# A two-layer hybrid decoder trunk: a shorter routing choice, token gathers over four PSUM banks and a second home for part of the gate weights

## The chip, the core and the metric

The kernel runs on one core of a Trainium2 chip. The metric is the device time of one execution in microseconds (us), the median of the runs. Below, PE is TensorE, DVE is VectorE, ACT is ScalarE, POOL is GpSimd, and SP is SyncE, which issues nearly all loads of weights.

## What is computed

Two layers act on 256 tokens of width 1024, and a last RMSNorm follows. Each layer has a mixing half (one input projection, then chunked gating, dilated attention and retention side by side, then an output projection) and a mixture of 16 experts, of which each token uses two:

```python
h = rms_norm(x, norm1)
z = h @ w_in                       # split among gating, attention, retention
x = x + concat(A, B, C) @ w_out
t = rms_norm(x, norm2)
g_logits = t @ router_g + router_gb            # 4 groups
g_idx = argmax(g_logits); g_w = softmax(g_logits)[g_idx]
e_logits = (t @ router_e + router_eb)[g_idx]   # 4 experts of that group
top_v, top_i = top_k(e_logits, 2)
top_w = softmax(top_v) * g_w
for e in range(16):                # per token only its two experts count
    he = silu(t @ w_gate[e]) * (t @ w_up[e])
    y += combine[:, e] * (he @ w_down[e])
x = x + y
```

Everything is float32. The expert weights of a layer are 16 x 3 matrices of 1024 x 512, about 100 MB.

## The kernel before, in words

All is written by hand in five engine programs that meet through semaphores; each engine, and SP's list of loads, runs strictly in the written order.

**Mixing half.** Six pieces of `w_in` and two of `w_out` are loaded by SP (`load_piece`), split into a rounded and a remainder part by ACT (`split_hi`, L547) and DVE (`split_lo`, L1161), and multiplied on PE (L749). The mixing tables (`logc`, `decay`, `cos`, `sin`, `swap`, in this order in the tile `const`, 2048 columns together) are loaded once, at the start. DVE scales `logc` into `logq` (L1260, L1261) ahead of the remainder split of the piece ZA.

**Routing.** Token tile 0 and then tile 1 are routed (`route`, L916). For each, `choose` on DVE (L1379 to L1396) makes the group and the two experts: sixteen small instructions, each waiting for the one before (`link`). PE turns the assignment into ranks (L953, L954), DVE turns ranks into the 0/1 matrices `pick` (L1208), and `gather_first` (L975, with eight filler products at L985, `WARM`) collects the tokens of the first eight experts' first half into `xT`.

**Experts.** A layer's experts go in eight pairs, here called items 0 to 7. An item on PE (`item`) is: 32 products with the gate weights, 32 with the up weights (both L1061), a middle part, and 32 with the down weights (L1093). The middle part scatters the item before (L1045), transposes the hidden values (L1073), turns the next item's pick (`turn_pick`, L1015 and L1018) and, in items 1, 3 and 5 (`GATHER_IN`), gathers four experts' tokens (`gather`, L1006). A gather has eight chunks of four products; its outputs alternate between PSUM banks 4 and 5, so chunk c waits (`tokens_ready`) until ACT (L674) or DVE (L1488) has copied chunk c-2 to `xT`.

**Weights.** Each pair's gate, up and down weights are 4.19 MB each. `up_w` and `down_w` have one home each, and the gate weights two (`gate_b` for even items, `gate_a` for odd ones). A home is refilled in two halves, each as soon as PE has used it: `upped`, `downed` and `gated` count the halves used. SP waits for these in a fixed order (`load_halves`, L410 to L421):

```python
load_gate(first + 2, 0)
load_up(first + 1)
load_down(first + 1)
load_up(first + 2)
load_gate(first + 3, 1)
load_down(first + 2)
load_up(first + 3)
load_down(first + 3)
```

and from item 4 on gate, up, down for each item. Ahead of that, `up_w` of item 0 is loaded after the last input projection, `gate_b` after attention, and `down_w` and `gate_a` in two parts as the output projection ends.

The final norm's gain is loaded by POOL into the place of `decay` once the second layer's retention has used it (`final_loaded`).

Of the kernel before, what the change touches and what calls it, by code (L numbers as in the profile page):

```python
# [19 lines left out]
I32 = mybir.dt.int32  # L20
ALU = mybir.AluOpType
# [23 lines left out]
GATHER_IN = {1: (0, 1), GROUP - 1: (1, 0), GROUP + 1: (1, 1)}  # L45
ROUTE = GROUPS + EXPERTS
WARM = 8
# [7 lines left out]
               ("before", P), ("slot", SLOTS), ("prio", EXPERTS), ("causal", P)]  # L55
# [8 lines left out]
def constant_table():  # L64
# [35 lines left out]
    put("prio", np.tile(EXPERTS - np.arange(EXPERTS), (P, 1)))  # L100
# [23 lines left out]
def hybrid_trunk(nc, x_in, norm1, w_in, a_ln_g, a_ln_b, a_ws, a_bs, ret_gn, w_out, norm2, router_g, router_gb,  # L124
                 router_e, router_eb, w_gate, w_up, w_down, final_norm, table, out):
    ctx = ExitStack()
    with ctx:
# [50 lines left out]
        def shared(cols):  # L178
# [18 lines left out]
        ws = sb("ws", [P, 4, P])  # L197
        mix_a = [over("mix_a_hi", [P, 2, SEQ], nc.sbuf_base - 4 * 4 * P)]
        sgate = sb("sgate", [P, T, C_W])
        wsT = sb("wsT", [P, 4, P])  # L200
        mix_a.append(over("mix_a_lo", [P, 2, SEQ], nc.sbuf_base - 4 * 4 * P))
        pick = over("pick", [P, T, 2 * GROUP, SLOTS], nc.sbuf_base - 4 * T * GROUP_SLOTS)
        ln_g = sb("ln_g", [P, A_W])
        ln_b = sb("ln_b", [P, A_W])
        gn_g = sb("gn_g", [P, C_W])
# [20 lines left out]
             [("logit", ROUTE), ("gmax", 1), ("gsh", 4), ("gexp", 4), ("gsum", 1), ("gw", 1), ("geq", 4), ("gp", 1),  # L226
              ("gpen", 4), ("sel", EXPERTS), ("m1", 1), ("eq1", EXPERTS), ("p1", 1), ("oh1", EXPERTS),
              ("sel2", EXPERTS), ("m2", 1), ("eq2", EXPERTS), ("p2", 1), ("oh2", EXPERTS), ("d", 1), ("e", 1),
              ("e1", 1), ("w1", 1), ("w2", 1), ("t1", EXPERTS), ("assign", EXPERTS), ("cw", EXPERTS),
              ("rank", EXPERTS)]}  # L230
        fullest = sb("fullest", [P, 1])
# [17 lines left out]
        mixedT = [scores.rearrange("p j s -> p (j s)")[:, 0:D].rearrange("p (c t) -> p c t", c=DC), work0.rearrange("p (c t) -> p c t", c=DC)]  # L249

# [43 lines left out]
        range_zeroed, last_zeroed = signal("range_zeroed", 1), signal("last_zeroed", 1)  # L294
# [11 lines left out]

        gated, upped, gate_tanh = signal("gated", 2, 8), signal("upped", 2, 8), signal("gate_tanh", 1)
# [6 lines left out]
        VSTEPS = 124  # L314
# [65 lines left out]
        def _(sp):  # L380
            sp.dma_start(x[:], x_in.rearrange("b (t p) d -> p (b t) d", p=P)).then_inc(x_loaded.sem, 16)
            sp.wait_ge(range_zeroed.sem, 1)
            for l in range(DEPTH):
# [21 lines left out]
                def load_halves(dst, src, loaded, used, g, q, back=0, halves=(0, 1), experts=(0, 1)):  # L405


                    for b in halves:
# [7 lines left out]
                        if dst is down_w:  # L416
                            part = slice(2 * b, 2 * b + 2), slice(None)
                        else:
                            part = slice(4 * b, 4 * b + 4), slice(None)
                        for e in experts:  # L420
                            sp.dma_start(dst[:, e, part[0], part[1]], src[bass.ds(q, 1), :, e, part[0], part[1]]  # L421
                                         .rearrange("q p c n -> (q p) c n")).then_inc(loaded[b].sem, 16)

                for j in range(6):
                    load_piece(j, w_in_p[bass.ds(l, 1), :, :, PIECE_COL[j]:PIECE_COL[j] + COLS]
                               .rearrange("l p c n -> (l p) c n"))
                    if l == 0 and j == BK:
                        sp.dma_start(const[:, CONST_FIRST:], table[:, CONST_FIRST:]).then_inc(const_loaded.sem, 16)
                for n in range(2):
                    load_piece(6 + n, w_out_p[bass.ds(l, 1), :, :, n * COLS:(n + 1) * COLS]  # L430
                               .rearrange("l p c n -> (l p) c n"))

                sp.wait_ge(projected.sem, projected.at(l, BV + 1))
# [3 lines left out]
                load_halves(gate_w[0], gate_d, gate_loaded[0], None, None, l * PAIRS)  # L437

                for n in range(2):
# [3 lines left out]
                    load_halves(gate_w[1], gate_d, gate_loaded[1], None, None, l * PAIRS + 1, experts=(1 - n,))  # L443

# [7 lines left out]
                def load_gate(g, o):  # L452
                    load_halves(gate_w[o], gate_d, gate_loaded[o], gated, g, pair(g), 2)
# [15 lines left out]
                with sp.Fori(first + 4, last, 2) as g0:  # L469
                    for o in range(2):  # L470
                        load_gate(g0 + o, o)
                        load_up(g0 + o)
                        load_down(g0 + o)
# [1076 lines left out]
```

## Time and profile before

| what | value |
|---|---|
| median of 3 runs | 709.01 us (708.47 to 709.81) |
| the profiled execution | 711.25 us, its span 709.5 us |
| PE busy | 670.8 us (95% of the span), 3452 products |
| DVE, ACT, POOL busy | 304.1, 192.6, 16.0 us |
| moved by DMA | 240.96 MB, mean 340 GB/s |
| mean granted clock of PE | 0.994 |

The profiled execution took 2.24 us more than the median, and its span is 1.75 us shorter than its time. Times in the views count from the span's start. The first layer's experts run from about 137 to 351 us and the second's from about 482 to 697 us; the second layer's events come some 345.2 us after the first's.

### The profile page before, as it was taken

What the parts mean: (1) busy time and instruction counts of PE and PEld (TensorE: products, weight loads), DVE (VectorE), ACT (ScalarE), POOL (GpSimd) and SP (SyncE); (2) the same over time, 40 slices, a digit from 0 to 9 for tenths busy, and PEclk for the clock granted to TensorE, in tenths of its full rate; (3) what the DMA queues carried; (4) which work ended last, traced back from release to release, by engine and by line L of the source; (5) the groups of instructions that cost most, each with busy time, mean ns of one, the idle gap of its engine ahead of it and who ended that gap; (6) DMA issues with size and microseconds to landing.
All of it is one profiled execution on the core that took longest, in us unless ns stands there. A gap on an engine that the chain in (4) does not pass through costs nothing.

```text
span 709.5 us, 9174 instructions
## 1 busy us (share of the span) xinstructions
PE 670.8 (95%) x3452; PEld 385.0 (54%) x3452; DVE 304.1 (43%) x651; ACT 192.6 (27%) x342; POOL 16.0 (2%) x29
## 2 busy tenths in 40 slices
PE   6999999999999999997999999999999999999884
PEld 5878878633443443542388878784353453453331
DVE  4478986602232221321474888773131331231224
ACT  3457543311101201201154654432111111121102
POOL 3000000200000000000020000000000000000000
PEclk9999999999999999999999999999999999999997
DMA  9984059999999999999986331998999999999981
GB/s 337 325 293 172 1 217 374 382 404 412 424 408 398 421 421 421 421 421 422 399 262 233 121 117 44 424 392 332 423 406 412 384 425 420 421 422 420 421 373 61
DMA packets 46026, 240.96 MB, mean 340 GB/s; under 512 B 3456, under 2 KB 3648, under 8 KB 21280
## 3 DMA queue, kind: packets, MB, share of 16 engines
q1 hardware_dynamic: 44800, 238.21, 83.5%
q0 software_dynamic: 1040, 2.04, 1.3%
q8 instruction: 28, 0.46, 0.3%
q10 hardware_dynamic: 144, 0.13, 0.1%
q14 instruction: 14, 0.11, 0.0%
HBM read 239.32 MB, written 1.05 MB: 339 GB/s over the span
## 4 chain that ended last, share of the span: by engine, by line
PE 86%; DMA 8%; DVE 2%; ACT 2%; issue 1%; DVEq 0%; ACTq 0%; SPq 0%
PE psum L1061 28%; PE psum L749 22%; PE psum L1093 14%; DMA up_w<-in_w_up 7%; PE psum L769 4%; PE psum L1045 4%; PE psum L1006 3%; PE psum L734 1%; ACT xT L674 1%; PE psum L975 1%; PE psum L1073 1%; PE psum L916 1%; DMA x<-in_x 1%; PE psum L1015 1%; PE psum L828 1%
## 5 line engine op out<-in xcount | busy, mean ns | idle before, releaser
L749 PE MATMUL psum<-piece_hi,hT_part 128*128 128x512 f32 x416 | 130.2, 394 | 0.0
L1061 PE MATMUL psum<-up_w,xT 128*64 128x512 f32 x512 | 113.3, 593 | 5.3 <-DMA up_w<-in_w_up 5.3
L1093 PE MATMUL psum<-down_w,scores 128*64 128x512 f32 x512 | 113.5, 595 | 0.6 <-ACT scores L683 0.6
L749 PEld LDWEIGHTS psum<-piece_hi,hT_part 128*128 128x128 f32 x416 | 76.7, 188 | 16.9 <-issue 1.7
L749 PE MATMUL psum<-piece_lo,hT_part 128*128 128x512 f32 x208 | 81.2, 390 | 0.0
L1061 PEld LDWEIGHTS psum<-up_w,xT 128*64 128x64 f32 x512 | 37.7, 137 | 77.0 <-issue 67.9
L1093 PEld LDWEIGHTS psum<-down_w,scores 128*64 128x64 f32 x512 | 36.6, 137 | 64.6 <-issue 63.0
L1493 DVE TENSOR_TENSOR y_lo<-psum,y_hi 128x512 fp32r<-128x512 f32 x32 | 22.1, 692 | 110.8 <-ACT y_hi L690 110.8
L1061 PE MATMUL psum<-gate_a,xT 128*64 128x512 f32 x256 | 56.8, 593 | 3.0 <-DMA gate_a<-in_w_gate 3.0
L1061 PE MATMUL psum<-gate_b,xT 128*64 128x512 f32 x256 | 56.4, 593 | 0.0
L1472 DVE SCALAR_TENSOR_TENSOR work<-work,psum 128x512 f32<-128x512 f32 x16 | 11.0, 688 | 103.0 <-ACT work L681 103.0
L1475 DVE SCALAR_TENSOR_TENSOR work<-work,slot_scales,psum 128x512 f32<-128x512 f32 x16 | 12.0, 748 | 92.4 <-PE psum L1061 92.4
L690 ACT ACTIVATE y_hi<-psum 128x512 fp32r<-128x512 f32 x32 | 19.1, 597 | 97.3 <-PE psum L1093 97.3
L683 ACT ACTIVATE scores<-psum 128x512 f32<-128x512 f32 x16 | 9.6, 598 | 129.5 <-PE psum L1073 129.5
L749 PEld LDWEIGHTS psum<-piece_lo,hT_part 128*128 128x128 f32 x208 | 39.0, 188 | 8.4
L1161 DVE TENSOR_TENSOR piece_lo<-down_w,piece_hi 128x2048 fp32r<-128x2048 f32 x16 | 36.2, 2285 | 16.5 <-ACT piece_hi L547 16.5
L1467 DVE TENSOR_TENSOR x<-psum,x 128x512 f32<-128x512 f32 x64 | 40.9, 684 | 3.2 <-PE psum L1045 3.2
L1061 PEld LDWEIGHTS psum<-gate_a,xT 128*64 128x64 f32 x256 | 18.7, 137 | 39.9 <-issue 33.6
L1061 PEld LDWEIGHTS psum<-gate_b,xT 128*64 128x64 f32 x256 | 18.9, 137 | 34.8 <-issue 33.0
L681 ACT ACTIVATE work<-psum,slot_scales 128x512 f32<-128x512 f32 x16 | 11.0, 687 | 91.7 <-PE psum L1061 91.5
L547 ACT ACTIVATE piece_hi<-down_w 128x2048 fp32r<-128x2048 f32 x16 | 29.9, 1910 | 6.2 <-DMA down_w<-in_w_in 6.2
L769 PE MATMUL psum<-gate_b,up_w 128*128 128x256 f32 x128 | 28.9, 388 | 0.6 <-issue 0.5
(237 smaller groups left out, 764.1 us busy)
## 6 DMA issues: line engine op xcount, KB each, us to landing
up_w<-in_w_up SPq DMA_DIRECT2D x32, 2048.0 KB, 15.0
down_w<-in_w_down SPq DMA_DIRECT2D x64, 1024.0 KB, 11.8
gate_b<-in_w_gate SPq DMA_DIRECT2D x32, 1024.0 KB, 13.7
gate_a<-in_w_gate SPq DMA_DIRECT2D x32, 1024.0 KB, 16.4
up_w<-in_w_in SPq DMA_DIRECT2D x6, 2048.0 KB, 12.4
down_w<-in_w_in SPq DMA_DIRECT2D x4, 2048.0 KB, 21.1
down_w<-in_w_out SPq DMA_DIRECT2D x4, 2048.0 KB, 7.8
up_w<-in_w_in SPq DMA_DIRECT2D x4, 1024.0 KB, 8.5
```

Of the source, the lines that this page charges most:

```text
L547: act.activation(piece_hi[HI_BUFFER[j]][:, 4 * b:4 * b + 4, :], piece[j][:, 4 * b:4 * b + 4, :], ACT.Copy).then_inc(piece_hi_ready.sem, 1)
L690: act.activation(y_hi[:, n * COLS:(n + 1) * COLS], psum[:, 2 + n, :], ACT.Copy).then_inc(y_hi_ready.sem, 1)
L749: ins = pe.matmul(o, src[a][:, c, t * P:(t + 1) * P], w[b][:, c, :], start=(c == 0 and n == 0), stop=(c == DC - 1 and n == len(parts) - 1))
L769: ins = pe.matmul(o, w[:, c, m * P:(m + 1) * P], hT_first[:, c, :], start=(c == 0), stop=(c == DC - 1))
L1006: ins = pe.matmul(gather_out(q, b, c), part[:, t, c, :], pick[:, t, experts].rearrange("p e s -> p (e s)"), start=(t == 0 and part is x_hi ...
L1045: ins = pe.matmul(psum[:, added_bank(i, n, t), :], pickT[:, i % 2, t, :], part[:, n * COLS:(n + 1) * COLS], start=(part is y_hi), stop=(pa ...
L1061: ins = pe.matmul(psum[e * SLOTS:(e + 1) * SLOTS, bank, :], xT[:, c, k:k + SLOTS], w[:, e, c, :], start=(c == 0), stop=(c == DC - 1))
L1093: ins = pe.matmul(psum[e * SLOTS:(e + 1) * SLOTS, 2 + n, :], heT[:, c, e * SLOTS:(e + 1) * SLOTS], down_w[:, e, c, n * COLS:(n + 1) * COLS ...
L1161: V.tensor_tensor(piece_lo[j][part], piece[j][part], piece_hi[HI_BUFFER[j]][part].bitcast(F32), ALU.subtract).then_inc(piece_split.sem, 1)
L1467: V.tensor_tensor(xs, psum[:, added_bank(i, n, t), :], xs, ALU.add).then_inc(x_added.sem, 1)
L1475: V.scalar_tensor_tensor(he, sig, slot_scales[:, i % 2, 1:2], psum[:, 1, :], ALU.mult, ALU.mult).then_inc(he_ready.sem, 1)
L1493: V.tensor_tensor(y_lo[:, ys], psum[:, 2 + n, :], y_hi[:, ys].bitcast(F32), ALU.subtract).then_inc(y_lo_ready.sem, 1)
```

## The change

Four things are edited together.

1. **The choice.** `choose` uses the instructions MAX (the eight largest values of a row) and MAX_INDEX (where they stand) in place of reductions, comparisons and priorities. Its chain is nine instructions long instead of sixteen. The fillers in `gather_first` go from eight to three.
2. **The gathers.** They rotate over four banks, so that chunk c waits for chunk c-4, and the waits for the last two chunks move to the start of the next item. The gather of item 1 moves to item 0, half of it before the transposes of the hidden values and half behind them.
3. **A home for two of the eight chunks of gate weights.** Chunks 6 and 7 (`TAIL`, 1.05 MB) of items 0 and 4 go to the 8 KB of each partition where the mixing tables lie (`gate_tail`), and those of items 2 and 6 to their old place. They have loads of their own (`load_tail`): item 0's once the tables have been used, item 2's behind `down_w` and `gate_a`, those of items 4 and 6 both behind item 4's gate weights. The tables are therefore loaded again in the second layer, behind the piece CQK, and DVE's scaling of `logc` moves behind the split of ZA.
4. **The last gain** goes to a place of its own over `ws`, `ln_g` and `ln_b` (`last_gain`) and is loaded after the second layer's output projection.

```diff
-GATHER_IN = {1: (0, 1), GROUP - 1: (1, 0), GROUP + 1: (1, 1)}
+GATHER_IN = {0: (0, 1), GROUP - 1: (1, 0), GROUP + 1: (1, 1)}
+GATHER_BANKS = {(0, 1): (4, 5, 6, 7), (1, 0): (4, 5, 1, 0), (1, 1): (4, 5, 1, 0)}
-WARM = 8
+PADS = 8 - GROUPS
+WARM = 3
+TAIL = DC - 2
...
+        gate_tail = const[:, CONST_AT["logc"][0]:CONST_AT["before"][0]].rearrange("p (e c n) -> p e c n", e=2, c=DC - TAIL)
...
-            return psum[:, 4 + c % 2, 0:HALF_SLOTS]
+            return psum[:, GATHER_BANKS[q, b][c % 4], 0:HALF_SLOTS]
...
+                    if l > 0 and j == CQK:
+                        mixing = slice(CONST_AT["logc"][0], CONST_AT["before"][0])
+                        sp.dma_start(const[:, mixing], table[:, mixing]).then_inc(const_loaded.sem, 16)
...
+                sp.wait_ge(decayed.sem, decayed.at(l, 1))
+                load_tail(0, l * PAIRS)
                 sp.wait_ge(projected.sem, projected.at(l, BV + 1))
                 load_halves(up_w, up_d, up_loaded, upped, first, l * PAIRS, 1)
...
-                load_halves(gate_w[0], gate_d, gate_loaded[0], None, None, l * PAIRS)
+                load_halves(gate_w[0], gate_d, gate_loaded[0], None, None, l * PAIRS, top=TAIL)
...
+                load_tail(1, l * PAIRS + 2)
...
+                        if i == 0:
+                            load_tail(0, pair(g0))
+                            load_tail(1, pair(g0 + 2))
...
-            pool.wait_ge(decayed.sem, decayed.at(DEPTH - 1, 1))
-            pool.dma_start(C("decay"), final_norm
+            pool.wait_ge(out_done.sem, out_done.at(DEPTH - 1, 2 * T))
+            pool.dma_start(last_gain[:], final_norm
...
-                    for c in range(DC):
-                        if c >= 2:
-                            tokens_ready(pe, g0, q, b, c - 2)
+                    for c in chunks:
+                        if c == 0:
+                            pe.wait_ge(pickT_ready.sem, pickT_ready.item(g0, i, 1))
+                        if c == 3 and i > 0:
+                            pe.wait_ge(heT_ready.sem, heT_ready.item(g0, i, 1))
+                        if c >= 4:
+                            tokens_ready(pe, g0, q, b, c - 4)
...
                     if i > 0:
                         scatter(g0, i - 1, (0,))
+                    else:
+                        gather(g0, 0, range(0, DC // 2))
...
-                        gather(g0, q, b)
-                        tokens_ready(pe, g0, q, b, DC - 2)
-                        tokens_ready(pe, g0, q, b, DC - 1)
+                        gather(g0, i, range(DC // 2 if i == 0 else 0, DC))
+                        tokens_ready(pe, g0, *GATHER_IN[i], DC - 4)
+                        tokens_ready(pe, g0, *GATHER_IN[i], DC - 3)
...
+                    link(V.max(R["gtop"], padded))
+                    link(V.max_index(gtop_at[:, t, :], R["gtop"], padded))
+                    link(V.tensor_tensor(R["gout"], C("index")[:, PADS:PADS + GROUPS], gtop_at[:, t, 0:1].to_broadcast([P, GROUPS]), ALU.not_equal))
...
+                    link(V.max(R["top"], R["sel"]))
+                    link(V.max_index(top_at[:, t, :], R["top"], R["sel"]))
```

How the order of instructions moves is shown at three places. First, PE in item 0 of a layer, from the up products to the down products. Before:

```order
L1061 MATMUL psum<-up_w,xT 64x512 [waits up_loaded1]
L1061 MATMUL psum<-up_w,xT 64x512 x7
L1071 REGISTER_ALU
L1073 MATMUL psum<-const,work 128x128 [waits he_ready]
L1073 MATMUL psum<-const,work 128x128 x3
L1015 MATMUL psum<-const,pick 128x128 [waits pickT_ready]
L1015 MATMUL psum<-const,pick 128x128
L1018 MATMUL psum<-token_scales,pick 64x2 x4
L1087 ISA [waits heT_ready]
```

After, where L1035 is the gather, L1112 the transposes and L1044 and L1047 the turning of the pick:

```order
L1098 MATMUL psum<-up_w,xT 64x512 x7
...
L1035 MATMUL psum<-pick,x_hi 128x256 [waits picked]
L1035 MATMUL psum<-pick,x_lo 128x256
...
L1112 MATMUL psum<-const,work 128x128 [waits he_ready]
L1112 MATMUL psum<-const,work 128x128 x3
...
L1035 MATMUL psum<-pick,x_hi 128x256 [waits xT_ready]
L1035 MATMUL psum<-pick,x_lo 128x256
...
L1044 MATMUL psum<-const,pick 128x128 [waits xT_ready_d]
L1044 MATMUL psum<-const,pick 128x128
L1047 MATMUL psum<-token_scales,pick 64x2 x4
L1125 ISA [waits heT_ready]
```

Sixteen gather products now stand ahead of the transposes and sixteen behind them; in item 1 none are left.

Second, SP's loads ahead of the experts' loop. Before:

```order
L421 DMA down_w<-in_w_down 128x2048 [waits out_done]
L421 DMA down_w<-in_w_down 128x2048
L421 DMA gate_a<-in_w_gate 128x2048 x2
L447 TENSOR_LOAD items [waits items_ready]
L421 DMA gate_b<-in_w_gate 128x2048 [waits gated]
```

After (the rows from the first tail load on; `const` is the tables' place):

```order
L433 DMA const<-in_w_gate 128x2x1024 [waits decayed]
L421 DMA up_w<-in_w_up 128x2x2048 [waits projected,upped]
L421 DMA up_w<-in_w_up 128x2x2048 [waits upped]
L429 DMA gate_b<-in_w_gate 128x2048 [waits attended]
L429 DMA gate_b<-in_w_gate 128x2048
L429 DMA gate_b<-in_w_gate 128x1024 x2
...
L433 DMA gate_b<-in_w_gate 128x2x1024
L466 TENSOR_LOAD items [waits items_ready]
L429 DMA gate_b<-in_w_gate 128x2048 [waits gated]
```

Item 0's tail goes ahead of `up_w`, and item 2's tail (into `gate_b`) ahead of the wait for the items; the loads behind keep their order and their waits.

Third, DVE's choice for the first token tile. Before (the middle rows of each chain are left out):

```order
L1379 SCALAR_TENSOR_TENSOR r_logit<-psum,rstd,rb 128x20 [waits routed]
L1380 TENSOR_REDUCE r_gmax<-r_logit 128x1 [waits v_step]
...
L1393 TENSOR_SCALAR r_oh<-r_eq,r_p 128x16 [waits v_step]
L1394 TENSOR_TENSOR r_assign<-r_oh 128x16 [waits v_step]
```

After:

```order
L1421 SCALAR_TENSOR_TENSOR r_logit<-psum,rstd,rb 128x20 [waits routed]
L1423 MAX r_gtop<-r_logit 128x8 [waits v_step]
L1424 MAX_INDEX gtop_at<-r_gtop,r_logit 128x8 [waits v_step]
L1425 TENSOR_TENSOR r_gout<-const,gtop_at 128x4 [waits v_step]
L1426 SCALAR_TENSOR_TENSOR r_sel<-r_gout,r_logit 128x16 [waits v_step]
L1430 MAX r_top<-r_sel 128x8 [waits v_step]
L1431 MAX_INDEX top_at<-r_top,r_sel 128x8 [waits v_step]
L1432 TENSOR_TENSOR r_oh<-const,top_at 128x32 [waits v_step]
L1434 TENSOR_TENSOR r_assign<-r_oh 128x16 [waits v_step]
```

The chain is still serial: every row waits for the one above it.

## Rows read from the trace of the kernel before

**Rows 1.** The page's slices of the span (17.7 us each): GB/s moved.

```profile
GB/s 337 325 293 172 1 217 374 382 404 412 424 408 398 421 421 421 421 421 422 399 262 233 121 117 44 424 392 332 423 406 412 384 425 420 421 422 420 421 373 61
```

**Rows 2.** Windows, first layer: start:end, length, engines' busy time, PEclk, DMA share, GB/s.

```profile
141.00:148.00 7.00, 7.00 (x42) 2.48 (x40) 0.69 (x1) 1.13 (x3) 0.00 (x0) 1.00 0.99 364
...
171.50:174.50 3.00, 3.00 (x16) 0.89 (x12) 0.00 (x0) 0.00 (x0) 0.00 (x0) 1.00 0.98 369
174.50:230.00 55.50, 54.45 (x277) 24.20 (x276) 15.28 (x27) 7.75 (x16) 0.00 (x0) 1.00 1.00 410
230.00:336.00 106.00, 101.26 (x515) 43.36 (x514) 23.89 (x39) 15.50 (x32) 0.00 (x0) 1.00 1.01 421
```

**Rows 3.** Windows, second layer.

```profile
483.50:488.50 5.00, 5.00 (x26) 1.60 (x24) 1.69 (x12) 0.61 (x2) 0.00 (x0) 1.00 0.40 103
...
516.70:519.70 3.00, 3.00 (x16) 0.89 (x12) 0.00 (x0) 0.00 (x0) 0.00 (x0) 1.00 0.88 311
519.70:575.20 55.50, 54.46 (x277) 24.18 (x276) 15.24 (x27) 7.75 (x16) 0.00 (x0) 1.00 1.00 408
```

**Rows 4.** Timeline of SP's queue, first layer: start, length, issue.

```profile
171.48 3.81 SPq L413 DMA_DIRECT2D up_w<-in_w_up  x2
...
211.67 4.44 SPq L421 DMA_DIRECT2D down_w<-in_w_down  x4
```

**Rows 5.** Waits of PE, 110 to 356 us: total, times, longest (us).

```profile
PE psum L1061 <- DMA up_w<-in_w_up: 2.6, 2, 1.3
...
PE psum L1061 <- DMA gate_a<-in_w_gate: 1.2, 1, 1.2
```

**Rows 6.** Timeline of DVE, the choice of token tile 1, first and last step.

```profile
129.09 0.24 DVE L1379 SCALAR_TENSOR_TENSOR r_logit<-psum,rstd,rb 128x20 f32<-128x20 f32 x1 [1.14 <-PE psum L916]
...
132.59 0.17 DVE L1394 TENSOR_TENSOR r_assign<-r_oh 128x16 f32<-128x16 f32 x1
```

**Rows 7.** Timeline of PE, fillers and ranks.

```profile
130.78 2.01 PE L985 MATMUL psum<-x_hi 128*128 128x512 f32 x8
132.81 0.40 PE L953 MATMUL psum<-r_assign,const 128*128 128x16 f32 x2
```

**Rows 8.** Timeline of PE, item 0 from the up products on.

```profile
144.46 7.07 PE L1061 MATMUL psum<-up_w,xT 128*64 128x512 f32 x32
152.38 0.75 PE L1073 MATMUL psum<-const,work 128*128 128x128 f32 x4 [0.84 <-DVE work L1475]
...
154.00 7.09 PE L1093 MATMUL psum<-down_w,scores 128*64 128x512 f32 x32 [0.31 <-ACT scores L683]
```

**Rows 9.** Timeline of PE, the gather of item 1: first, eighth and ninth product.

```profile
177.44 0.28 PE L1006 MATMUL psum<-pick,x_hi 128*128 128x256 f32 x1
...
178.25 0.28 PE L1006 MATMUL psum<-pick,x_lo 128*128 128x256 f32 x1
178.69 0.38 PE L1006 MATMUL psum<-pick,x_hi 128*128 128x256 f32 x1 [0.16 <-ACT xT L674]
```

**Rows 10.** Timeline of PE, the middles of item 2 (no gather) and item 3.

```profile
204.70 0.50 PE L1045 MATMUL psum<-y_hi,pickT 128*128 128x512 f32 x1
...
207.94 7.07 PE L1093 MATMUL psum<-down_w,scores 128*64 128x512 f32 x32
...
228.68 0.50 PE L1045 MATMUL psum<-y_hi,pickT 128*128 128x512 f32 x1
...
237.75 7.07 PE L1093 MATMUL psum<-down_w,scores 128*64 128x512 f32 x32
```

**Rows 11.** Windows with loads of 4 KB rows (x) and of 2 KB rows (w_in).

```profile
3.00:5.00 2.00, 0.00 (x0) 0.00 (x0) 0.00 (x0) 0.00 (x0) 0.00 (x0) 1.00 1.03 411
346.00:351.00 5.00, 5.00 (x23) 1.47 (x20) 0.69 (x1) 0.75 (x2) 0.00 (x0) 1.00 1.05 386
```

**Rows 12.** Timeline of DVE: the scaling of logc, and the second split behind it.

```profile
26.47 0.34 DVE L1261 TENSOR_SCALAR sgate<-const,q_inverse 128x256 f32<-128x256 f32 x1
...
39.57 2.29 DVE L1161 TENSOR_TENSOR piece_lo<-down_w,piece_hi 128x2048 fp32r<-128x2048 f32 x1 [1.16 <-ACT piece_hi L547]
```

More of the change, by code:

```diff
@@ L99, in constant_table @@
     put("slot", np.tile(1 + np.arange(SLOTS), (P, 1)))
[L100 removed]
+    put("index", np.tile(np.arange(EXPERTS), (P, 1)))
     put("causal", (i[:, None] <= i[None, :]) * 1.0)
@@ L305, in hybrid_trunk @@
         down_loaded = [signal(f"down_loaded{b}", 32) for b in range(2)]
+        tail_loaded = [signal(f"tail_loaded{k}", 16) for k in range(2)]
         gated, upped, gate_tanh = signal("gated", 2, 8), signal("upped", 2, 8), signal("gate_tanh", 1)
@@ L418, in load_halves @@
                         else:
-                            part = slice(4 * b, 4 * b + 4), slice(None)
+                            part = slice(4 * b, min(4 * b + 4, top)), slice(None)
                         for e in experts:
@@ L468, in _ @@
                 load_down(first + 3)
[L469 to L473, printed above, removed]
+                with sp.Fori(first + 4, last, 4) as g0:
+                    for i in range(4):
+                        load_gate(g0 + i, i % 2)
+                        if i == 0:
+                            load_tail(0, pair(g0))
+                            load_tail(1, pair(g0 + 2))
+                        load_up(g0 + i)
+                        load_down(g0 + i)
             out_t = out.rearrange("b (t p) d -> p (b t) d", p=P)
@@ L667, in copy_pick, with copy_tokens @@
                     act.activation(pickT[:, i % 2].rearrange("p t n -> p (t n)"), psum[:, 4, 0:SEQ], ACT.Copy).then_inc(pickT_ready.sem, 1)
-                def copy_tokens(g0, q, b):
+                def copy_tokens(g0, q, b, chunks=range(DC)):
                     first = (q, b) == (0, 0)
-                    for c in range(DC) if first else range(0, DC, 2):
+                    for c in chunks if first else chunks[::2]:
                         act.wait_ge(gathered.sem, gathered.group(g0, q, gathered_count(b, c | 1 if first else c)))
@@ L684, in item @@
                     if i in GATHER_IN:
-                        copy_tokens(g0, *GATHER_IN[i])
+                        copy_tokens(g0, *GATHER_IN[i], range(DC // 2 if i == 0 else 0, DC))
                     if i < PAIRS - 1:
@@ L1058, in item @@
                                 pe.wait_ge(loaded[c // 4].sem, loaded[c // 4].at(turn_of, loaded[0].turn))
+                            if bank == 0 and i % 2 == 0 and c == TAIL:
+                                arrived = tail_loaded[i % 4 // 2]
+                                pe.wait_ge(arrived.sem, arrived.group(g0, i // 4, 16))
                             for e in range(2):
                                 k = (i % GROUP) * P + e * SLOTS
+                                weights = gate_tail[:, e, c - TAIL] if bank == 0 and i % 4 == 0 and c >= TAIL else w[:, e, c, :]
                                 ins = pe.matmul(psum[e * SLOTS:(e + 1) * SLOTS, bank, :], xT[:, c, k:k + SLOTS],
-                                                w[:, e, c, :], start=(c == 0), stop=(c == DC - 1))
+                                                weights, start=(c == 0), stop=(c == DC - 1))
                             if c % 4 == 3:
@@ L1397, in choose @@
+                    V.tensor_scalar(R["gsh"], groups, R["gtop"][:, 0:1], None, ALU.subtract)
+                    ins = V.tensor_tensor(R["d"], R["top"][:, 1:2], R["top"][:, 0:1], ALU.subtract)
                     if t == T - 1:
```

83 lines of the change are left out of this document (44 added, 39 removed).

## The prediction

> **What bounds the kernel now.** I read the page's slices first, then windows of the two expert stretches, then SP's queue against PE's timeline. In the slices [rows 1] the reader is to see a plateau: from slice 14 to slice 19 (about 231 to 337 us), and again in the second layer from slice 33 to slice 38, the loads run at 420 to 425 GB/s without a dent, while in slice 5 they stand still. The windows [rows 2] give the plateau as 421 GB/s over 106 us. PE is busy too, but in the last item of a layer it waits for weights: 2.6 us for up, 1.2 us for gate, 3.8 us together [rows 5]. So the second half of each expert stretch belongs to the stream of weights, and whatever PE saves there turns into more waiting.
>
> The question is then what sets the end of that stream. It can only carry what has a home. In the first layer it runs a little short at 141 to 148 us (364 GB/s), at 171.5 to 174.5 (369), and between 174.5 and 230 (410 on average); after that it never does [rows 2]. In the second layer it all but stops at 483.5 to 488.5 (103 GB/s), and dips at 516.7 to 519.7 (311) and in the next 55.5 us (408) [rows 3]. Each dip is SP waiting for PE to free a home. The one that matters below is `up_w` for item 2: SP issues it at 171.48 us [rows 4], when PE has done the first half of item 1's up products. From it on, 17 loads of 4.19 MB remain (up of item 2, gate of 3, down of 2, up and down of 3, and three for each of items 4 to 7): 71.3 MB, or 169.4 us at 421 GB/s. So the layer's end is that release, plus 169.4 us, plus the dips behind it, plus a fixed rest. The dips behind cost (421 - 410)/421 x 55.5 = 1.45 us in the first layer [rows 2] and (421 - 408)/421 x 55.5 = 1.71 us in the second [rows 3]; the last of them goes with the release of `down_w` for item 3, at 211.67 us [rows 4].
>
> **The choice.** Before, sixteen steps run from 129.09 to 132.76 us [rows 6], 0.23 us each. Nine at that pace end at 131.15. PE's eight fillers take 2.03 us until the ranks start at 132.81 [rows 7], 0.254 each; three end at 131.54. So the ranks start at 131.54, 1.27 us sooner, and the fillers set that, with 0.39 us to spare for MAX and MAX_INDEX, which this trace does not show. Bounds: the gain cannot pass 1.27; with the four new instructions at twice a plain step (0.46) the chain ends at 132.07 and 0.74 is left. I take 1.27, because all other steps on so few columns lie close to one pace. The first tile's choice lies beside the output projection and gives nothing.
>
> **The gathers.** Products of a gather follow each other at (178.25 - 177.44)/7 = 0.116 us, and then wait for a copy [rows 9]. In item 0 the change adds 32 of them, 3.71 us. They fill what PE idles there now, 0.84 us for the hidden values and 0.31 us for their copy [rows 8], so item 0 becomes 3.71 - 1.15 = 2.56 us longer. Item 1 loses its gather: a middle with one takes 237.75 - 228.68 = 9.07 us, one without 207.94 - 204.70 = 3.24 [rows 10], so 5.83 us go. Items 3 and 5 keep their 32 products but not the waits, 5.83 - 3.71 = 2.12 us less each. Up to item 2 PE gains 1.27 + 5.83 - 2.56 = 4.54 us, in the whole layer 8.78.
>
> Now the order counts. `up_w` for item 2 is released behind the longer item 0 but ahead of what item 1 saves: 2.56 - 1.27 = 1.29 us later than now. SP waits there in order, so gate of 3, down of 2 and all others stand behind it. All releases after it come 4.54 us sooner or better, so the later dips close: -1.45 us and -1.71 us.
>
> **The home.** Item 0's tail is loaded while nothing else is (about slice 5, 1 GB/s [rows 1]), which shortens `gate_b`'s load, but the next loads wait for the output projection anyhow. Item 2's tail fills the holes at 141 to 148 us and 483.5 to 488.5 us [rows 2, 3]. That moves 1.05 MB ahead, but the stream then only reaches the closed door of `up_w` for item 2 sooner, and stands there longer: by my sum about 0.95 + 0.37 + 1.29 = 2.6 us without loads in the first layer, where the first two terms are the holes at 141 and 171.5 us. Items 4 and 6 bring their tails forward inside a full stream, which changes no sum of bytes. So the home gives nothing by itself. It does cut rows of 8 KB to rows of 4 KB: behind the release, four pieces of 1.05 MB a layer. Loads with 4 KB rows (x, at the start) ran at 411 GB/s and with 2 KB rows at 386 [rows 11], so 4.19 MB take 10.20 us in place of 9.96: +0.24 us. Bounds: 0, and 0.90 at the 2 KB rate; 4 KB is its own row, so I take 0.24. The Trainium skill (Perfetto Trace Analysis, DMA Optimizations) holds that joining loads of 2 KB into 4 or 8 KB can raise a DMA-bound kernel's throughput dramatically, which speaks against cutting rows here. By that rule read at its strongest the term is the upper bound, 0.90, and the sum 1.3 us higher.
>
> **At nothing.** The tables' second load (1.05 MB, 2.7 us at 386 GB/s) comes behind CQK, in slices 21 and 22, which move 262 and 233 GB/s [rows 1]; without that room it would cost at most its 2.7 us. Scaling `logc` behind ZA's split (the longer of two steps is 0.34 us) fits the 1.16 us that DVE idles ahead of the next split [rows 12]. The last gain (0.52 MB, 1.25 us) falls into the second layer's hole of 3.8 us [rows 3] together with item 2's tail (2.5 us); what does not fit stands ahead of the closed door, not behind it.
>
> **The sum.** First layer: +1.29 - 1.45 + 0.24 = +0.08. Second: +1.29 - 1.71 + 0.24 = -0.18. Together -0.1 us against the profiled execution's 711.25 us, which lies 2.24 above the median. The median of 709.01 becomes **708.9 us**: no change that can be told, since a measurement of this kernel tells 0.2%, or 1.4 us.
>
> **The rivals.**
>
> *The stream runs through.* If the door of `up_w` does not bind, every hole closes: in the first layer 0.95 + 0.37 + 1.45 - 0.24 = 2.53 us; in the second (421 - 103)/421 x 5 = 3.78, + 0.78 + 1.71 - 0.24, less 1.25 for the gain, 4.78 us. That gives 709.0 - 7.3 = 701.7 us. For it: the tail is there to fill the holes. Against: it needs the release 2.6 us sooner than my sum, and item 0 grows. Whole I give it 0.03; part of it, with 1.4 to 3 us gained because the dips behind cost more than the windows' means show, or because item 0 hides more, 0.15.
>
> *PE's savings carry through*: 2 x 8.78 = 17.6 us, 691.4 us. The gather's waits are real [rows 9], but it would need a stream that can still run faster, and 106 us at 421 GB/s [rows 2] beside 3.8 us of waiting [rows 5] say that it cannot. 0.03. The Trainium skill (Perfetto Trace Analysis, Optimizing Tensor Performance) wants matmul groups rotated over PSUM banks so that copies out of one overlap the next group's products; by that rule this is the gain to expect.
>
> *Slower: the choice stays as long as it was.* Place: MAX and MAX_INDEX in the second tile's chain. If each takes 0.63 us, nine steps are as long as sixteen, the 1.27 us are gone, and item 0's 2.56 us delay the door unrelieved: +2.5 us, **711.4 us**. It counts as slower from about 0.5 us for each of the four on, when under 0.56 us of the gain is left. Against: every other step on so few columns takes about 0.23. 0.10. Rows of 4 KB near the 2 KB rate, or copies that hold PE up in item 0, bring another 0.07.
>
> **How the numbers follow.** Forecast 0.62; faster 0.03 + 0.15 + 0.03 = 0.21; slower 0.10 + 0.07 = 0.17. The range reaches up to the slower rival, 711.4, and down to 706.2, which takes in most of the partial case; the whole of the stream's case and PE's case are left out.
>
> **What would show it.** In the changed profile the ranks of tile 1 start some 1.3 us sooner after the second routing; item 0's middle takes about 5 us where it took 2.5, and item 1's some 3.2. `up_w` for item 2 is issued near 172.8 us, behind a hole of 2 to 4 us, in the second layer too, where the hole at 484 to 488 us is gone; from there on no hole. PE's waits for weights grow from 3.8 to about 12.5 us a layer, from item 5 on. I am wrong if PE's waiting does not grow, if loads still pause behind 180 us, or if the hole at 172 us is missing.

## The result: 0.39% faster, and the profile after

The changed kernel takes 706.81 us in the median of 6 runs (706.07 to 708.03), the kernel before 708.81 us in as many: ratio 0.9961 (its time over that of the kernel before, as for every ratio below), 95% interval 0.9944 to 0.9978, or 1.6 to 4.0 us less. 708.9 us, no change, was predicted; the time lies inside the range, in the part given to a rival. The profiled execution took 706.83 us, span 705.0.

Nearly every step came as forecast. DVE's choice for the second tile (timeline of DVE; start, length):

```profile
128.59 0.24 DVE L1421 SCALAR_TENSOR_TENSOR r_logit<-psum,rstd,rb 128x20 f32<-128x20 f32 x1 [1.14 <-PE psum L940]
128.87 0.17 DVE L1423 MAX8 r_gtop<-r_logit 128x8 f32<-128x8 f32 x1
129.07 0.09 DVE L1424 MATCH_VALUE_LOAD gtop_at<-r_gtop,r_logit 128x8 f32 x1
129.15 0.16 DVE L1424 FIND_INDEX8 gtop_at<-r_gtop,r_logit 128x8 uint32<-128x8 f32 x1
...
130.47 0.17 DVE L1434 TENSOR_TENSOR r_assign<-r_oh 128x16 f32<-128x16 f32 x1
```

MAX takes 0.17 us and MAX_INDEX two instructions of together 0.25; the chain is 2.05 us long, where [rows 6] have 3.67. PE's timeline shows the fillers, the ranks, item 0's middle and, last, item 1's:

```profile
130.28 0.86 PE L1009 MATMUL psum<-x_hi 128*128 128x512 f32 x3
130.97 0.29 PE L977 MATMUL psum<-r_assign,const 128*128 128x16 f32 x2
...
149.50 0.39 PE L1035 MATMUL psum<-pick,x_hi 128*128 128x256 f32 x1
...
151.50 0.66 PE L1112 MATMUL psum<-const,work 128*128 128x128 f32 x4
151.91 0.36 PE L1035 MATMUL psum<-pick,x_hi 128*128 128x256 f32 x1
...
154.44 1.06 PE L1131 MATMUL psum<-down_w,scores 128*64 128x512 f32 x4
...
175.17 0.50 PE L1074 MATMUL psum<-y_hi,pickT 128*128 128x512 f32 x1
...
178.42 1.92 PE L1131 MATMUL psum<-down_w,scores 128*64 128x512 f32 x8
```

The ranks start 1.84 us sooner than in [rows 7]; 0.5 of that is there before the choice begins (128.59 us in place of 129.09), so the choice gives about 1.3. Item 0's middle takes 4.94 us (149.50 to 154.44), item 1's 3.25. Item 3's, which keeps its gather, takes 7.02 us (223.13 to 230.15) where [rows 10] have 9.07; 2.12 less was forecast. The filled holes and the closed door stand in the windows (start:end, length, engines' busy time, PEclk, DMA share, GB/s):

```profile
141.00:148.00 7.00, 7.00 (x42) 2.50 (x40) 0.69 (x1) 1.14 (x3) 0.00 (x0) 1.00 1.01 421
171.00:174.00 3.00, 3.00 (x16) 1.05 (x14) 0.00 (x0) 0.00 (x0) 0.00 (x0) 1.00 0.72 240
174.50:230.00 55.50, 55.50 (x290) 24.95 (x286) 17.03 (x30) 8.35 (x17) 0.00 (x0) 1.00 1.01 421
230.00:336.00 106.00, 95.86 (x478) 37.44 (x480) 20.21 (x32) 13.01 (x27) 0.00 (x0) 1.00 1.01 420
483.50:488.50 5.00, 5.00 (x34) 1.77 (x32) 0.69 (x1) 1.13 (x3) 0.00 (x0) 1.00 1.01 418
513.80:518.00 4.20, 4.20 (x22) 1.43 (x20) 0.00 (x0) 0.00 (x0) 0.00 (x0) 1.00 0.37 113
520.00:575.20 55.20, 55.20 (x293) 24.79 (x294) 16.39 (x29) 8.79 (x19) 0.00 (x0) 1.00 1.01 421
```

Against [rows 2, 3]: the holes at 141 and 484 us are gone, the loads pause at 171 and 514 us instead ((421 - 240)/421 x 3 = 1.3 us and 3.1 us lost; 2.6 was forecast for the first layer), and behind that no dip is left (421 where 410 and 408 stood). PE's waits for weights, first layer:

```profile
PE psum L1098 <- DMA up_w<-in_w_up: 5.9, 5, 1.3
PE psum L1098 <- DMA gate_a<-in_w_gate: 4.3, 4, 1.3
```

10.2 us in place of 3.8 [rows 5]: most of what PE saved became waiting. So what moved the time? The layer's end can be read in two rows: SP's issue of `up_w` for item 2 (the door), and PE's start of the second half of item 7's up products, which waits for the last load but one. Before (two rows of PE, first and second layer):

```profile
337.18 3.65 PE L1061 MATMUL psum<-up_w,xT 128*64 128x512 f32 x16 [1.32 <-DMA up_w<-in_w_up]
683.24 3.65 PE L1061 MATMUL psum<-up_w,xT 128*64 128x512 f32 x16 [1.31 <-DMA up_w<-in_w_up]
```

After, the same rows of PE, and SP's:

```profile
335.16 3.65 PE L1098 MATMUL psum<-up_w,xT 128*64 128x512 f32 x16 [1.32 <-DMA up_w<-in_w_up]
678.77 3.65 PE L1098 MATMUL psum<-up_w,xT 128*64 128x512 f32 x16 [1.31 <-DMA up_w<-in_w_up]
```

```profile
171.91 3.81 SPq L421 DMA_DIRECT2D up_w<-in_w_up  x2
515.80 3.80 SPq L421 DMA_DIRECT2D up_w<-in_w_up  x2
```

With the door before at 171.48 [rows 4] and 516.75 us, the stretch from door to that row fell from 165.70 and 166.49 us to 163.25 and 162.97: 2.5 and 3.5 us less, where the record has 1.45 - 0.24 = 1.21 and 1.71 - 0.24 = 1.47. This is the place where the prediction and the trace part.

### The profile page after: what moved, and what is told of

Read it like the earlier page. It is cut to its first block, busy times and chain, and to the rows that moved or that the text cites. A ratio compares the mean times of both kernels' runs of the same rounds, so it can differ in the third digit from the quotient of the medians.

```text
span 705.0 us, 9165 instructions
## 1 busy us (share of the span) xinstructions
PE 663.3 (94%) x3442; PEld 380.0 (54%) x3442; DVE 299.0 (42%) x632; ACT 192.5 (27%) x342; POOL 16.0 (2%) x29
## 3 DMA queue, kind: packets, MB, share of 16 engines
HBM read 240.37 MB, written 1.05 MB: 342 GB/s over the span
## 4 chain that ended last, share of the span: by engine, by line
PE 74%; DMA 22%; DVE 1%; issue 1%; SPq 1%; ACT 1%; DVEq 0%
PE psum L1098 22%; PE psum L773 22%; DMA up_w<-in_w_up 22%; PE psum L1131 10%; PE psum L793 4%; PE psum L1074 3%; PE psum L1035 2%; PE psum L758 1%; PE psum L999 1%; PE psum L940 1%; DMA x<-in_x 1%; PE psum L1112 1%; PE psum L852 1%; PE psum L809 1%; SPq L421 1%
## 5 line engine op out<-in xcount | busy, mean ns | idle before, releaser
L1098 PE MATMUL psum<-gate_b,xT 128*64 128x512 f32 x224 | 49.6, 593 | 0.0
L1098 PEld LDWEIGHTS psum<-gate_b,xT 128*64 128x64 f32 x224 | 16.5, 137 | 30.3 <-issue 28.5
```

The lines of the kernel that those rows point to most:

```text
L1098: ins = pe.matmul(psum[e * SLOTS:(e + 1) * SLOTS, bank, :], xT[:, c, k:k + SLOTS], weights, start=(c == 0), stop=(c == DC - 1))
```

## The experiments

Two theories were put to the test. *The recorded sum*: a layer ends at the door plus the stream behind it, and the dips cost what the windows' means show. *Theory B* ("theory now" in the expectations): a delay of the door is partly given back, because earlier loads still move when it opens, and because a load lands with the last of its sixteen parts (each load sends sixteen updates to its semaphore).

**One part alone.** The kernel before with each part of the change by itself.

> The kernel before with the nine-step choice and three fillers alone. By the recorded sum the door (up_w of item 2) opens 1.27 us sooner in each layer and nothing else changes: -2.5 us, about 706.3, ratio 0.9964. Rival, a stream with a backlog at the door: at 171 us loads issued before are still being moved, so an earlier door gains little by itself: 0 to -1 us, ratio 0.9986 to 1.

706.28 us, ratio 0.9963 (0.9949 to 0.9978): -2.6 us, as recorded; the rival's 0.9986 to 1 is out. The door stands at

```profile
170.23 3.81 SPq L416 DMA_DIRECT2D up_w<-in_w_up  x2
...
513.62 3.82 SPq L416 DMA_DIRECT2D up_w<-in_w_up  x2
```

In the first layer the stream doesn't pause there (422 GB/s from 171 to 175 us); in the second it loses 0.8 us in the 4 us behind the door.

> The kernel before with the four-bank gathers and the move from item 1 to item 0 alone. By the recorded sum the door opens 2.56 us later in each layer and the dips behind it close (-1.45 and -1.71): +2.0 us, about 710.8, ratio 1.0028. Rival, a stream with a backlog at the door, which hides some of the delay, or dips that cost more than their means: -2 to 0 us, ratio 0.997 to 1.

709.21 us, ratio 1.0005 (0.9992 to 1.0018): +0.35 us, interval -0.6 to +1.3. The recorded +2.0 lies outside; the rival's upper end, 0, lies inside. The rows are

```profile
173.66 0.38 SPq L414 DMA_DIRECT2D up_w<-in_w_up  x1
...
518.38 3.82 SPq L414 DMA_DIRECT2D up_w<-in_w_up  x2
```

```profile
336.47 3.65 PE L1073 MATMUL psum<-up_w,xT 128*64 128x512 f32 x16 [1.31 <-DMA up_w<-in_w_up]
...
681.11 3.65 PE L1073 MATMUL psum<-up_w,xT 128*64 128x512 f32 x16 [1.30 <-DMA up_w<-in_w_up]
```

The door is 2.2 and 2.3 us later (the second layer's counted from the first's end), and door to PE's row takes 162.81 and 162.73 us.

> The kernel before with the second home for chunks 6 and 7, the tables' second load and the moved last gain alone. By the recorded sum the home gives nothing and its 4 KB rows cost 0.24 us a layer: +0.5 us, ratio 1.0007, and the loads stand still at the door for about 1.3 us (0.95 + 0.37) in the first layer. Rival, the stream runs through: the filled holes at 141 and 484 us count, -1 to -4 us, ratio 0.994 to 0.9986.

709.45 us, ratio 1.0003 (0.9986 to 1.0019): +0.2 us; the home gives nothing that can be told, as recorded. Of the first layer's pause only 0.6 us came where 1.3 was expected. The three parts add up to -2.05 us, the whole change to -2.0 in the medians, each with an interval of about 1 us either way: no interplay is needed, and the gathers' term is the one whose interval leaves its recorded size out.

**The door held.** Does the missing 1.7 us come from what the gathers save on PE, or from the stream alone? One wait more on SP delays the door and leaves PE's work as it is:

```diff
+                sp.wait_ge(upped.sem, upped.at(first + 2, 2 - upped.turn))
+                settle(sp)
                 load_up(first + 2)
```

> The kernel before, with one wait more on SP: the first half of up_w for item 2 is issued only when PE has done all of item 1's up products, so the door opens some 3.4 us later (174.9 in place of 171.5 us) and PE does nothing else than before. By the recorded sum (a door's delay counts in full, less the dips behind it, 1.45 and 1.71): +2.0 and +1.7 us a layer, +3.7 us, ratio 1.0052. Theory now: when the door opened, 0.8 and 0.5 MB of earlier loads were still moving, and a dip costs more than its mean rate because a load lands with the last of its sixteen parts; so the delay is mostly given back: 0 to +1 us, ratio 1.000 to 1.0014.

711.48 us, ratio 1.0026 (1.0011 to 1.0040): +1.8 us, interval 0.8 to 2.8. It lies between the two; the recorded 3.7 is out, and theory B, with 0 to 1, gave back too much. SP's rows, PE's rows and three windows:

```profile
175.05 0.89 SPq L413 DMA_DIRECT2D up_w<-in_w_up  x2
...
521.00 0.94 SPq L413 DMA_DIRECT2D up_w<-in_w_up  x2
```

```profile
337.83 3.65 PE L1063 MATMUL psum<-up_w,xT 128*64 128x512 f32 x16 [1.32 <-DMA up_w<-in_w_up]
...
683.80 3.65 PE L1063 MATMUL psum<-up_w,xT 128*64 128x512 f32 x16 [1.30 <-DMA up_w<-in_w_up]
```

```profile
171.00:175.00 4.00, 4.00 (x19) 1.26 (x16) 0.10 (x1) 0.00 (x0) 0.00 (x0) 1.00 0.38 158
200.00:210.00 10.00, 10.00 (x56) 4.56 (x54) 4.75 (x10) 1.04 (x3) 0.00 (x0) 1.00 1.02 424
210.00:220.00 10.00, 10.00 (x48) 3.46 (x46) 1.38 (x2) 1.20 (x2) 0.00 (x0) 1.00 1.01 419
```

In the kernel before, the last two of these windows are

```profile
200.00:210.00 10.00, 10.00 (x56) 4.54 (x54) 4.75 (x10) 1.05 (x3) 0.00 (x0) 1.00 0.99 401
210.00:220.00 10.00, 10.00 (x50) 3.47 (x47) 1.38 (x2) 1.19 (x2) 0.00 (x0) 1.00 0.97 370
```

The door is 3.57 and (from the end of the first layer) 3.60 us later than in the first trace, 7.2 together, and only 1.8 arrive at the end: 5.4 us are given back with PE's work untouched (5.1 against the third trace of the kernel before, below). From the door on it takes 162.78 and 162.80 us, 162.81 and 162.73 with the gathers alone: **where the door opens on an empty stream and no dip follows, door to PE's row takes 162.8 us with rows of 8 KB, with PE's savings and without.** An empty stream alone doesn't do it: in the second layer of the home alone the door opens on one too, but the dips behind it stay (402 to 406 GB/s from 540 to 570 us), and it takes 165.2 us.

> The changed kernel with the same wait on SP. Here no dip is left behind the door and 0.3 and 0 MB are still moving when it opens. If the door sets the end of the layer, the 3.4 us count nearly in full: +5.5 to +6.8 us against the changed kernel, about 712.3 to 713.6, ratio 1.005 to 1.007 to the kernel before. Rival, the stream has slack that PE hides: under +2 us, ratio under 0.9998.

714.31 us, ratio 1.0067 (1.0052 to 1.0082), by the two ratios 7.5 us over the changed kernel.

```profile
175.90 0.89 SPq L421 DMA_DIRECT2D up_w<-in_w_up  x2
...
523.57 0.95 SPq L421 DMA_DIRECT2D up_w<-in_w_up  x2
```

```profile
339.08 3.65 PE L1100 MATMUL psum<-up_w,xT 128*64 128x512 f32 x16 [1.33 <-DMA up_w<-in_w_up]
...
686.61 3.65 PE L1100 MATMUL psum<-up_w,xT 128*64 128x512 f32 x16 [1.32 <-DMA up_w<-in_w_up]
```

The door was held by 4.0 and (from the end of the first layer) 3.9 us here, and nearly all of it counts: after the change the door does set the end.

**Three more traces**, of the two kernels unchanged, for what still lay open.

> The kernel before, unchanged, for a second trace. From the door to the landing of item 7's up weights the first trace has 165.65 and 166.45 us; an empty stream at the door takes 162.7 (gathers alone, door held). If the 6.7 us between are what this kernel always loses, the sum of the two layers is 332 us again and the whole 711; if 2.2 of them belonged to that one execution, which lay 2.2 us above the median, the sum is near 330 and the whole near 709.

> The same once more: with two further traces the size of this loss in an ordinary execution can be told, as the sum of door to landing over both layers less 325.4 us. Recorded for it: 3.16 us. By the runs with the door held and with the gathers alone: 4.2 to 5.3 us.

> The changed kernel, unchanged, for a second trace: door to landing stays at 163.2 and 162.9 us (within 0.3), since nothing is left in the stream when the door opens and no dip follows.

They took 711.23, 709.73 and 707.02 us. The changed kernel's second trace has 162.8 us in the first layer, 0.4 less than its first and so just outside the 0.3 expected, and 163.0 in the second. With the packets' and landings' records, door to landing comes apart. Sums over both layers, in us: the stretch; 2 x 67.1 MB at 421 GB/s, the loads from the door to item 7's up weights; time in which the stream moved less than 421 GB/s; loads issued ahead of the door and still to move when it opened; and the rest, by which the last landing trails the mean of the bytes (what later loads have moved by then, at 421 GB/s). Beside it, for the loads that land late in each layer, the mean time from the first to the last of the sixteen semaphore updates of one load. Where two loads count on one semaphore, its updates are taken sixteen at a time, which can make their spread look too small; the up weights have one load to a semaphore, and alone they give 2.5 to 4.3 in the first three rows and 1.8 to 2.2 in the others.

```
                       door to    at 421   below   still to  trailing  first to last update
                       landing    GB/s      421      move              300-352   650-700 us
before, first trace     332.1     318.8     4.8      3.0       5.5       2.8       3.5
before, second          332.1     318.8     4.5      2.4       6.4       3.4       3.3
before, third           330.3     318.8     5.0      2.0       4.5       3.0       2.5
gathers alone           325.5     318.8     3.9      0.1       2.7       1.9       1.9
before, door held       325.5     318.8     4.1      0         2.6       1.9       1.9
after, first            326.1     318.8     4.0      0.7       2.7       2.2       1.8
after, second           325.8     318.8     4.1      0.4       2.5       1.8       1.9
```

The dips do close (some 3.3 us of the column "below 421" in the kernel before), but the restart of an empty stream costs about 1.8 us at a door in their place (in the 4 us behind the door with the gathers alone and with the door held, the bytes of 1.7 to 1.8 us are missing), so that column falls by only 0.8. What the record had no term for is the 2.0 to 3.0 us of loads that still moved at the door, and **2 to 4 us by which the last part of a load landed later than after the change** (4.5 to 6.4 in place of 2.5 to 2.7 in the column "trailing"): in every trace of before the sixteen parts of a load land 2.5 to 3.5 us apart, behind an emptied door 1.8 to 2.2. The Trainium skill (DMA: Bandwidth & Descriptors, Why a DMA increments its semaphore by 16 and not by 1) says that a DMA runs on up to 16 engines that finish independently, and that its semaphore counts them. The trace agrees: a load's sixteen updates come apart by the times in the table, and PE starts with the last.

So the kernel before loses 6.7 us over the 325.4 of an emptied door in the two executions that are long as a whole (711 us both times), and 4.9 in the third, at 709.7. Gathers alone (4.5 us of door, +0.35 measured) and the door held say 4.2 and 5.4, each within about 1 us. Recorded were 3.16.

**Rows of 4 KB.** Expert loads in the kernel before in rows of half the length, all but item 0's down and item 1's gate weights, which are loaded expert by expert and keep 8 KB (the cut shows the down and gate weights; the up weights are split in the same way):

```diff
+                        if experts == (0, 1):
+                            n = (part[0].stop - part[0].start) // 2
+                            for k in range(2):
+                                rows = slice(part[0].start + n * k, part[0].start + n * (k + 1))
+                                sp.dma_start(dst[:, :, rows, :], src[bass.ds(q, 1), :, :, rows, :]
...
                         for e in experts:
```

> The kernel before with every load of expert weights in rows of 4 KB in place of 8 KB (the same bytes, the same homes and waits). By the recorded term, 0.24 us for 4.19 MB, the 17 loads behind the door take 4.1 us longer a layer: +8.2 us, ratio 1.0116, and a plateau of 411 GB/s. At the 2 KB rate of the trace it would be 0.90 us for each: +30 us, ratio 1.043. If rows of 4 KB cost nothing: ratio 1.000, plateau 421.

715.41 us, ratio 1.0081 (1.0066 to 1.0096), +5.7 us; the recorded +8.2 (1.0116) is out.

```profile
171.00:175.00 4.00, 4.00 (x21) 1.22 (x17) 0.00 (x0) 0.00 (x0) 0.00 (x0) 1.00 1.01 393
200.00:210.00 10.00, 10.00 (x56) 4.59 (x54) 4.70 (x10) 1.04 (x3) 0.00 (x0) 1.00 1.03 412
...
230.00:336.00 106.00, 99.52 (x509) 42.75 (x510) 24.10 (x39) 15.48 (x32) 0.00 (x0) 1.00 1.03 409
```

The plateau is 409 GB/s, so the 4 KB row of [rows 11] was the right price (0.29 us for 4.19 MB where 0.24 was recorded). The whole costs less than 34 loads at that price (9.9 us): the slower stream no longer runs ahead of PE, so its dips close. By the packets, from door to landing it loses 0.8 us to stretches below 409 GB/s in both layers together, where the kernel before loses 4.5 to 5.0 to stretches below 421. The Trainium skill (Perfetto Trace Analysis, DMA Optimizations) holds that joining small transfers into larger ones can raise throughput dramatically. From 4 to 8 KB it is 3% here: the rule points the right way, its strong reading doesn't hold at this size.

**What to load while the door is shut.** In the changed kernel SP swaps two loads; `gate_a`'s home is free already:

```diff
-                load_up(first + 2)
                 load_gate(first + 3, 1)
+                load_up(first + 2)
```

> The changed kernel with one edit: SP loads the gate weights of item 3 ahead of the up weights of item 2, so a load with a free home stands ahead of the door. If the end of each layer is the door plus the stream behind it, the pauses at 171 us (1.3 us) and at 514 us (3.1 us) close and the time falls by 3.5 to 4.4 us against the changed kernel, to about 702.4 to 703.3, ratio 0.991 to 0.992 to the kernel before. Rival: the pauses only move (up_w of item 2 arrives late, or the wait moves to down_w of item 2) and the time stays at 706.8, ratio 0.997.

704.63 us, ratio 0.9942 (0.9926 to 0.9958): 1.3 us below the changed kernel by the ratios, 2.2 by the medians, and less than either end expected.

```profile
171.00:175.00 4.00, 4.00 (x22) 1.35 (x18) 0.00 (x0) 0.00 (x0) 0.00 (x0) 1.00 1.01 422
...
514.00:518.00 4.00, 4.00 (x22) 1.23 (x18) 0.00 (x0) 0.00 (x0) 0.00 (x0) 1.00 1.02 426
```

Both pauses are closed: by the packets the time below 421 GB/s falls from 4.0 to 1.1 us. But without the stop the sixteen parts land 2.6 and 2.9 us apart (late in each layer, as in the table), where the changed kernel has 2.2 and 1.8; the part that trails grows from 2.7 to 3.5 us, and so not all of it arrives. The same swap in the kernel before:

> The kernel before with the one swap: item 3's gate weights ahead of item 2's up weights. The recorded sum lets the layer end at the door plus the stream, so the 0.37 and 0.78 us lost at the door come back: -1.2 us, ratio 0.9984. Theory now: in this kernel the dips behind the door (waits for the homes of item 3 at 200 to 220 us) take back what is loaded sooner: 0 to -0.5 us, ratio 0.9993 to 1.

707.50 us, ratio 0.9976 (0.9963 to 0.9988): -1.7 us. Here the recorded sum (-1.2) lies inside the interval and theory B (0 to -0.5) outside. The pause at the door closes in both layers; the dips behind it then cost 2.0 us between 200 and 220 us, where the three traces of before have 1.6 to 1.8, so they take back only a part of the gain, and in the second layer nothing.

```profile
200.00:210.00 10.00, 10.00 (x54) 4.51 (x52) 4.75 (x10) 1.05 (x3) 0.00 (x0) 1.00 0.96 385
210.00:220.00 10.00, 10.00 (x50) 3.58 (x48) 1.38 (x2) 1.19 (x2) 0.00 (x0) 1.00 0.96 374
```

Next, with the swap, item 2's tail is loaded into the pause ahead of the output projection; and the same tail without the swap:

```diff
                 load_halves(gate_w[0], gate_d, gate_loaded[0], None, None, l * PAIRS, top=TAIL)
+                load_tail(1, l * PAIRS + 2)
...
-                load_tail(1, l * PAIRS + 2)
```

> The kernel of the run with item 3's gate weights ahead, and with item 2's tail loaded right behind item 0's gate weights, into the pause ahead of the output projection (114 to 117 us and 459 to 460 us). In that kernel 4.2 us of loads were queued at the tightest wait of the first layer and 2.4 us at that of the second, so the 1.05 MB (2.5 us) that move ahead should count in full in the first layer and by 0.5 to 1 us in the second: -2.7 to -3.5 us against it, about 701.1 to 701.9, ratio 0.989 to 0.990. Rival: the pause only moves to the next wait and the time stays at 704.6, ratio 0.994.

701.17 us, ratio 0.9878 (0.9861 to 0.9896): as expected (701.1 to 701.9), and faster than both kernels: by 8.2 us than the kernel before beside it (709.41) and, by the ratios, 5.9 us than the changed one.

> The changed kernel with item 2's tail loaded early (as in the run that also had item 3's gate weights ahead), without the swap. If the closed door sets the end of the layer, 2.5 us of earlier loading are lost at it: 706.8, ratio 0.997. Rival, the early tail itself gave the 3.5 us of that run: 703.3, ratio 0.992.

706.94 us, ratio 0.9967 (0.9954 to 0.9981): with the door shut the early tail is worth nothing, as expected.

Two variants follow. The first is the kernel of 701.17 us with the gather put back: `GATHER_IN` has item 0's entry at item 1 again, its banks are 4, 5, 1 and 0, and PE's first half of the gather and ACT's copies of it leave item 0. The second is the choice, the gathers and the swap without the third and fourth parts.

> The kernel of the run with item 3's gate weights ahead and item 2's tail early, with the gather put back from item 0 into item 1 (still over four banks). There the stream ran short only at 155 to 165 us (0.8 us lost) and at 480 to 506 us (3.1 us lost), where it waits for the up and down homes that item 0 and the start of item 1 free; with item 0's middle 2.5 us shorter these come sooner: -2 to -3.9 us against it, about 697.3 to 699.2, ratio 0.983 to 0.986. Rival: item 1, now 3.7 us longer, holds the next homes and the pause moves there: 701, ratio 0.988.

702.01 us, ratio 0.9892 (0.9874 to 0.9910): no gain; the rival held, and the stream dips again behind the door (413, 407 and 410 GB/s in the three windows of 10 us from 190 us on).

> The choice and the gathers of the change with the swap, but without the second home (nor the tables' second load and the moved last gain). By the recorded sum the home gives nothing and costs 0.5 us, so this should be as fast as the changed kernel with the swap, or 0.5 us faster: 704.1 to 704.6, ratio 0.9935 to 0.9942. Theory now: with no closed door behind them the holes at 141 and 484 us count, 0.95 and 3.8 us, less some 0.8 us that 8 KB rows give: +2 to +4 us, 706.6 to 708.6, ratio 0.997 to 0.9997.

703.03 us, ratio 0.9910 (0.9896 to 0.9924): below what both expected (0.9935 to 0.9942, and 0.997 to 0.9997), so theory B was wrong again. Without the home the kernel with the swap is faster than with it (0.9910 against 0.9942, 2.3 us by the ratios and 1.6 by the medians), though its stream falls to 320 GB/s at 480 to 490 us; why isn't shown. Of the kernels tried, the home pays only in the one with the swap and the early load.

## Why the prediction missed, point by point

- **What bounds the kernel**: right. The plateau stayed (420 GB/s, 230 to 336 us), PE's waits grew from 3.8 us in the first layer to 10.2 and 10.0 us a layer (about 12.5 were forecast), and holding the changed kernel's door by 7.9 us moved its end by 7.5.
- **The choice**: right in size; alone -2.6 us where 2 x 1.27 were recorded.
- **Item 0 and item 1**: 4.94 and 3.25 us (about 5 and 3.2). The door's delay came to 1.0 us a layer against the issue of item 0's up weights and against the first layer's end, where 1.29 stood: a little over-sized. The pause at the door came in both layers, but the first was 1.3 us where 2.6 were forecast, and some earlier loads still moved when the door opened (0.7 and 0.4 us in the two traces).
- **The step that failed**: "so the later dips close: -1.45 us and -1.71 us", together with "plus a fixed rest" in the sum for a layer's end. The dips closed, as forecast; what a later door gives back was mis-sized. The runs show 4.2 (gathers alone) to 5.4 us (door held) where 3.16 stood. The sum took only the mean rate of the stretch: it had no term for loads still moving at the door and none for the restart, and the rest isn't fixed, as the last part of a load trails by 4.5 to 6.4 us before and 2.5 to 2.7 after. With about 1.0 + 1.0 us for the doors, -4.2 to -5.4 given back and +0.5 for the rows the sum is -1.7 to -2.9 us; measured: -2.0, interval -4.0 to -1.6.
- **The rows**: 0.24 was recorded a layer; door to landing after is 0.2 to 0.3 us a layer over the kernels with 8 KB rows and an emptied door, and 4 KB alone ran at 409 GB/s. Right as a price.
- **The home gives nothing**: right (+0.2 us alone; with the swap the kernel without it was even 1.6 to 2.3 us faster, as long as the tail isn't loaded early).
- **The rivals**: the recorded "part of it", 1.4 to 3 us because the dips cost more than the windows' means show, is what happened, and it had 0.15. PE's savings did not carry through: item 3's gather lost its waits (7.02 us in place of 9.07), and PE's waits for weights grew. MAX and both instructions of MAX_INDEX take at most 0.17 us, as long as the chain's last step.

What stays open: why the parts of a load drift apart. Taken load by load, the updates narrow it down. In the first trace of the kernel before they are 1.9 us apart behind the first door (180 to 203 us) and up to 3.1 from 268 us on; in its second layer 1.8 us up to 550, 2.5 from 567, behind the dips, and for some loads over 4 from 653 us on, with no dip just ahead (421 GB/s from 640 to 655 us). With the door held they stay at 1.7 to 1.9 us from 191 and from 537 us to the end of each layer. The home alone opens its second door on an empty stream and keeps the dips behind it: 1.7 to 1.8 us from 535 to 560, mostly 2.5 and more from 564 on. So a stop at the door isn't enough where dips follow, and dips aren't the whole cause: three kernels with the swap (704.63, 701.17 and 703.03 us) have none behind the door, and means of 2.6 to 3.2 us. What else drives the parts apart, no run shows.

## What to carry to other kernels

In a kernel that a stream of loads bounds, ask at every wait of the issuing queue how many bytes are still moving and which load with a free home stands behind the waiting one: here swapping two lines closed the pause, and only then was the early load into more buffer space worth anything (0.9878 with the swap, 0.9967 without). A dip's price isn't its mean rate: measure from the release to the instruction that waits for the last load, and compare it with a run in which that release is simply held back. Where one trace carries a sum of 0.1 us made of terms of 3, take a second trace of the same kernel first: three of this one differ by 1.9 us in the one stretch that mattered (332.1 and 330.3 in the table).

## What was not expected of the hardware

A load's sixteen parts land 1.8 to 3.5 us apart in a full stream (means of the table), and at the low end of that where the door opened on an empty stream and no dip followed. A restart from empty costs some 1.8 us of the stream's time; against it stand landings that trail by about 1.4 us a layer less (an estimate from the table: half of 5.5 - 2.7, the means before and after). MAX_INDEX runs as two instructions, 0.09 and 0.16 us.
